# Output stages that take their unit of two chunks first, with the high part ahead of the square

**Trace summary.** How to read it: one execution, slowest core, us unless ns; L and a number is a source line. 1 busy time by engine, 2 the same in 40 slices (tenths; PEclk the granted TensorE clock), 3 DMA queues, 4 the chain that set the end, 5 groups by cost and what they waited for, 6 DMA issues and landing times.

```text
span 2474.9 us, 25723 instructions
## 1 busy us (share of the span) xinstructions
PE 2117.8 (86%) x9900; PEld 1533.2 (62%) x9900; DVE 932.6 (38%) x1123; ACT 653.3 (26%) x822; POOL 330.3 (13%) x348
## 2 busy tenths in 40 slices
PE   6997729777787738788788999999899999999997
PEld 5874613222232216676676788888688987888886
DVE  5429440000000025545446433343576425342433
ACT  4423111000000015344343322122322333221222
POOL 0000020000000001422404110010143301110110
PEclk9997869999999979989999999999899999999999
DMA  4220148999999962010010222222222222222220
GB/s 190 98 73 0 63 171 342 421 422 421 421 421 421 421 253 88 18 68 34 34 68 34 85 102 85 102 85 102 85 85 86 106 101 85 102 85 102 85 102 34
DMA packets 57479, 377.59 MB, mean 153 GB/s; under 512 B 8928, under 2 KB 9024, under 8 KB 13888
## 3 DMA queue, kind: packets, MB, share of 16 engines
q1 hardware_dynamic: 50544, 358.83, 37.1%
q0 software_dynamic: 6864, 17.76, 1.9%
HBM read 370.73 MB, written 15.26 MB: 156 GB/s over the span
## 4 chain that ended last, share of the span: by engine, by line
PE 61%; DMA 18%; DVE 9%; issue 4%; POOL 4%; ACT 4%; SPq 0%; POOLq 0%; ACTq 0%; DVEq 0%
PE bank L503 18%; PE bank L504 18%; PE bank L505 18%; DMA moe_w<-weights_in 16%; PE bank L720 2%; PE bank L697 2%; POOL q_dec L346 1%; POOL fx L2207 1%; DVE w_lo L1488 1%; POOL k_rot L2239 1%; PE bank L1023 1%; DVE tile L1605 1%; DVE u_lo L1845 1%; PE bank L618 1%; ACT w_hi L1082 0%
## 5 line engine op out<-in xcount | busy, mean ns | idle before, releaser
L503 PE MATMUL bank<-u_hi,w_hi 128*128 128x512 f32 x1216 | 488.7, 402 | 27.6 <-ACT fx L1314 17.4
L504 PE MATMUL bank<-u_lo,w_hi 128*128 128x512 f32 x1216 | 483.8, 398 | 0.0
L505 PE MATMUL bank<-u_hi,w_lo 128*128 128x512 f32 x1216 | 483.1, 397 | 0.0
L697 PE MATMUL bank<-moe_w,xe 128*64 128x512 f32 x1088 | 261.9, 629 | 89.2 <-DMA moe_w<-weights_in 88.1
L1488 DVE TENSOR_TENSOR w_lo<-raw,w_hi 128x2048 fp32r<-128x2048 f32 x80 | 193.9, 2425 | 298.0 <-ACT w_hi L1082 297.8
L503 PEld LDWEIGHTS bank<-u_hi,w_hi 128*128 128x128 f32 x1216 | 230.2, 189 | 90.4 <-ACT fx L1314 19.1
L504 PEld LDWEIGHTS bank<-u_lo,w_hi 128*128 128x128 f32 x1216 | 230.4, 190 | 56.1 <-issue 1.0
L505 PEld LDWEIGHTS bank<-u_hi,w_lo 128*128 128x128 f32 x1216 | 230.1, 189 | 56.6
L697 PEld LDWEIGHTS bank<-moe_w,xe 128*64 128x64 f32 x1088 | 90.8, 144 | 259.4 <-issue 259.3
L1082 ACT ACTIVATE w_hi<-raw 128x2048 fp32r<-128x2048 f32 x80 | 152.8, 1911 | 282.1 <-PE bank L505 281.4
L503 PE MATMUL bank<-w_hi,u_hi 128*128 128x256 f32 (+1 forms) x512 | 153.7, 300 | 12.4 <-DVE u_lo L1623 6.8
(11 more groups left out here) (400 smaller groups left out, 2704.7 us busy)
## 6 DMA issues: line engine op xcount, KB each, us to landing
moe_w<-weights_in SPq DMA_DIRECT2D x204, 1024.0 KB, 25.1
raw<-weights_in SPq DMA_DIRECT2D x128, 1024.0 KB, 4.8
y_pairs<-pair_rows POOLq DMA_DIRECT2D x4, 1024.0 KB, 8.0
par<-phase_in POOLq DMA_DIRECT2D x1, 2204.5 KB, 8.2
res<-x_in SPq DMA_DIRECT2D x1, 2048.0 KB, 7.9
token_rows<-xn POOLq DMA_DIRECT2D x1, 2048.0 KB, 8.8
v_rows<-vals SPq DMA_DIRECT2D x2, 1024.0 KB, 4.3
vals<-v_rows SPq DMA_DIRECT2D x2, 1024.0 KB, 7.8
```

What stands on the lines that cost most here:

```text
L503: nc.tensor.matmul(out_ap, a_hi, b_hi, start=first, stop=False)
L504: nc.tensor.matmul(out_ap, a_hi, b_lo, start=False, stop=False)
L505: return nc.tensor.matmul(out_ap, a_lo, b_hi, start=False, stop=last)
L697: mm = nc.tensor.matmul(bank[2 + j // 2][rows, :], xe[:, c, rows], moe_w[2 * j + b][:, w], start=c == 0, stop=c == KC - 1)
```

**Old kernel.**

| | us |
|---|---|
| median time of 3 runs | 2471.7 |
| time of the profiled execution | 2476.56 |
| its span in the trace | 2474.9 |
| PE busy in it | 2117.8 (86%) |
| DVE busy | 932.6 (38%) |
| ACT busy | 653.3 (26%) |
| POOL busy | 330.3 (13%) |

**Task.**

```python
h = h + mix
h = h + swiglu_ffn(rmsnorm(h, norm_ffn[layer]), ffn_w_in[layer], ffn_w_down[layer])

def swiglu_ffn(u, w_in, w_down):
    gate, up = jnp.split(u @ w_in, 2, axis=-1)
    return (jax.nn.silu(gate) * up) @ w_down      # hidden width 2816 = 22 chunks of 128

def rmsnorm(x, gain):
    xf = x.astype(jnp.float32)
    y = xf * lax.rsqrt(jnp.mean(xf * xf, axis=-1, keepdims=True) + NORM_EPS)
    return (y * gain.astype(jnp.float32)).astype(x.dtype)
```

**Modification.** A half of a stage now takes its short unit first: in stages of 10 chunks the units hold 2, 4 and 4 chunks, and the host lays the weights out to match. In `norm_rows` the high part of a row comes ahead of its square. In both row functions the split of the second unit of the second half now stands between the rows: on ScalarE ahead of the fourth row's work, on VectorE behind the fourth row's addition and ahead of its low part.

```diff
--- before.py
+++ after.py
@@ -804,22 +804,24 @@
 
             def out_rows(n0, n_chunks, source, ready=None, bank_free=None):
 
+                per_half = -(-n_chunks // 4)
+                lead = n_chunks - 4 * (per_half - 1)
                 for half in range(2):
-                    for q in range(-(-n_chunks // 4)):
-                        n = n0 + half * -(-n_chunks // 4) + q
+                    for q in range(per_half):
+                        n = n0 + half * per_half + q
                         unit_wait(n)
                         for d in range(4):
                             if bank_free is not None and half == 0 and q == 0:
                                 bank_free(d)
-                            for k in range(min(4, n_chunks - 4 * q)):
-                                c = 4 * q + k
+                            for k in range(4 if q else lead):
+                                c = lead + 4 * (q - 1) + k if q else k
                                 w = slice(k * 512 + d * P, k * 512 + d * P + P)
                                 if ready is not None and half == 0 and d == 0:
                                     ready(c)
                                 hi, lo = source(c)
                                 mm = product(bank[4 * half + d][:], w_hi[:, n % 2, w], w_lo[:, n % 2, w], hi, lo,
                                              c == 0, c == n_chunks - 1)
-                            if q == -(-n_chunks // 4) - 1 and d < 3:
+                            if q == per_half - 1 and d < 3:
                                 mm.then_inc(row_done, 1)
                         mm.then_inc(unit_used, 1)
 
@@ -1254,12 +1256,22 @@
 
             def norm_rows(k, n0, per_half, gains, from_added):
 
-                for half in range(2):
-                    for q in range(per_half):
-                        split(n0 + half * per_half + q + 1)
-                    for c in range(4 * half, 4 * half + 4):
-                        square(k, c, lambda c: act.wait_ge(h_added, from_added + c + 1))
-                        nc.scalar.activation(u_hi[:, c], hs[:, c], ACT.Copy, scale=gains[:, c:c + 1]).then_inc(u_hi_ready, 1)
+                def row(c):
+
+                    act.wait_ge(h_added, from_added + c + 1)
+                    nc.scalar.activation(u_hi[:, c], hs[:, c], ACT.Copy, scale=gains[:, c:c + 1]).then_inc(u_hi_ready, 1)
+                    square(k, c, lambda c: None)
+
+                for q in range(per_half):
+                    split(n0 + q + 1)
+                for c in range(3):
+                    row(c)
+                split(n0 + per_half + 1)
+                row(3)
+                for q in range(1, per_half):
+                    split(n0 + per_half + q + 1)
+                for c in range(4, KC):
+                    row(c)
 
             def root(k):
 
@@ -1827,23 +1839,37 @@
 
             def add_rows(n0, per_half, rows_from, k=None, gains=None):
 
-                for half in range(2):
-                    for q in range(per_half):
-                        n = n0 + half * per_half + q
-                        if n + 1 < N_UNITS:
-                            split(n + 1)
-                    for d in range(4):
-                        if d < 3:
-                            dve.wait_ge(row_done, rows_from + 3 * half + d + 1)
-                        else:
-                            dve.wait_ge(unit_used, n0 + (half + 1) * per_half)
-                        nc.vector.tensor_tensor(hs[:, 4 * half + d], bank[4 * half + d][:], hs[:, 4 * half + d], ALU.add) \
-                            .then_inc(h_added, 1)
-                        if k is not None:
-                            c = 4 * half + d
-                            dve.wait_ge(u_hi_ready, (2 + k) * KC + c + 1)
-                            nc.vector.scalar_tensor_tensor(u_lo[:, c], hs[:, c], gains[:, c:c + 1], u_hi[:, c].bitcast(F32),
-                                                           ALU.mult, ALU.subtract).then_inc(u_lo_ready, 1)
+                def add(c):
+
+                    half, d = c // 4, c % 4
+                    if d < 3:
+                        dve.wait_ge(row_done, rows_from + 3 * half + d + 1)
+                    else:
+                        dve.wait_ge(unit_used, n0 + (half + 1) * per_half)
+                    nc.vector.tensor_tensor(hs[:, c], bank[c][:], hs[:, c], ALU.add).then_inc(h_added, 1)
+
+                def low(c):
+
+                    if k is None:
+                        return
+                    dve.wait_ge(u_hi_ready, (2 + k) * KC + c + 1)
+                    nc.vector.scalar_tensor_tensor(u_lo[:, c], hs[:, c], gains[:, c:c + 1], u_hi[:, c].bitcast(F32),
+                                                   ALU.mult, ALU.subtract).then_inc(u_lo_ready, 1)
+
+                for q in range(per_half):
+                    split(n0 + q + 1)
+                for c in range(3):
+                    add(c)
+                    low(c)
+                add(3)
+                split(n0 + per_half + 1)
+                low(3)
+                for q in range(1, per_half):
+                    if n0 + per_half + q + 1 < N_UNITS:
+                        split(n0 + per_half + q + 1)
+                for c in range(4, KC):
+                    add(c)
+                    low(c)
 
             def inverse_root(k):
 
@@ -2289,7 +2315,8 @@
     k, n = w.shape
     short = -k % 512
     if short:
-        w = np.concatenate([w, np.zeros((short, n), w.dtype)])
+        lead = 512 - short
+        w = np.concatenate([w[:lead], np.zeros((short, n), w.dtype), w[lead:]])
     return w.reshape(-1, 4, P, n // 512, 512).transpose(3, 0, 2, 1, 4).reshape(-1, P, UNIT)
```

**Predicted.** TensorE was taken to bound the kernel where the change acts, except at two stalls. Removing these (12.8 us), plus below 1 us in each of two other norm stages, summed to about 13.5 us: 2458 us, range 2454 to 2464.

**Effect.** The edit hardly moved the run time (-0.49%).

The changed kernel takes 2463.37 us (median of 7 runs, 2457.14 to 2464.53) against 2472.23 us before (7 runs, 2469.92 to 2478.2). The ratio is 0.9951, with a 95% interval from 0.9935 to 0.9966: faster by about 12 us (8 to 16), with the medians 8.9 us apart. The times of one kernel spread by 7 to 8 us: three of the changed kernel's lie between 2457.1 and 2458.0 and four between 2463.4 and 2464.5. The execution traced after took 2457.42 us. The single stages are therefore read from the traces.

The account below looks back on a forecast made before the run.

Parts of the forecast that it names:

- The main cause: 10-chunk stage before the attention: TensorE idles of 2.74 and 4.94 us and their slow stretches go, 12.8 us gained.
- Two remedies, one for each stall: Same 10-chunk stage: shorter chain and rows every 2.8 us stop rows piling up; both stalls go, 12.8 us.
- The row chain: Rows of the 10-chunk stage before the attention: chain falls from 3.2 to about 2.65 us, the square's half microsecond removed.
- The split and the leading unit: Same stage, between halves: the split behind the third row is ready within the 5.6 us of the two-chunk leading unit.
- The other stages with norms: The other two stages with norms: gain below 1 us each, from the shorter chain.
- The last 10-chunk stage: 10-chunk stage at the end, without row chain: gains nothing; short leading units may bring waits of a few tenths of a microsecond.
- The strongest way to the other side: Both halves, both 10-chunk stages: 5.6 us leading unit too short; four stalls cost 23 us against 13.5, 2481 us; slower 0.01.

**Why the prediction held, and where a term was mis-sized.**

The prediction was 2458 us with a range of 2454 to 2464, from a gain of 13.5 us; the median came to 2463.37 us, near the upper end, and two of the seven runs lie above it. The medians are only 8.9 us apart. The traces put 14.5 us on the changed stages, so by them the gain was forecast 1 us too small; the interval of the timed ratio (8 to 16 us) holds both, the lowest times of the two kernels differ by 12.8 us and the highest by 13.7. Times of one kernel spread by 7 to 8 us from run to run, and that the median still fell inside the range, by 0.6 us, owes something to luck. What decides the spread was not tried.

**The main cause.** Two stalls of TensorE in the 10-chunk stage before the attention (the product of the first FFN's second part), and the stretches near half speed behind them, are gone. That stretch of the program took 362.91 us before and 349.36 after, 13.55 us less. Before, TensorE stood idle for 2.74 us in the second half, waiting for the weight split of that half's second unit (granted clock 0.53 over the next 6.7 us), and for 4.94 us at the end of the stage, waiting for GpSimd's sum of squares (0.50 over the next 4.0 us). After, it is busy for 69.91 of 70 us at a clock of 1.00. The first of the two was placed at the end of the first half in the prediction; it stands one unit of four chunks, about 11 us, later, but its cause, a split queued behind the late rows of the first half, is the one that was named.

**Two remedies, one for each stall.** A finished row of the product goes through a chain: VectorE adds it to the residual, ScalarE makes its high part, VectorE its low part. It was predicted that a shorter chain (the square moved behind the high part) and a slower arrival of rows (the short unit of two chunks first and not last) would together remove both stalls. With the row functions alone changed, the first stall went and 3.55 us of the second stayed; with the order of the units alone changed, the first stayed at 2.75 us and only 0.39 us of the second was left, in a wait for the last row's square. Each alone gave 8.4 us of the 13.55, and the two sums overlap: the shorter chain also cuts the second stall from 4.94 to 3.55 us, and with the new units the clock behind the first stall was 0.74 where it had been 0.53.

**The row chain.** Its time for one row was predicted to fall from 3.2 to about 2.65 us, by the square taken out of it. It fell to 2.15 us. This term was mis-sized: the low part on VectorE also fell, from between 1.24 and 1.29 us to 0.75, which the prediction left as it was. With the square behind the high part, GpSimd's sum of squares starts later and falls at most on the end of the low part. With the sum cut to 8 of 512 columns in the kernel before, the low part took 0.75 us with the square still ahead, and a row's chain 2.67 us. At 2.65 us too the chain would, by reckoning, have kept up with rows that come every 2.8 us, so the forecast did not depend on this.

**The split and the leading unit.** The change also lets the weight split of the second half's second unit run between the rows of the first half. It was predicted that this split would be ready within the 5.6 us of the leading unit, the one of two chunks. It is, with about 1.3 us to spare. With the split put back behind four rows TensorE waited 0.69 us and the stretch took 0.94 us more, at full clock. So this move is worth about 1 us of the 13.55, by one trace.

**The other stages with norms.** Below 1 us each was predicted, from the shorter chain; 0.65 and 0.62 us were measured (234.76 to 234.11 and 244.52 to 243.90). With the row functions alone changed they took 234.11 and 243.90 us, with the order of the units alone 234.75 and 244.52, so the gain comes with the row functions.

**The last 10-chunk stage.** The second part of the second FFN, which no norm follows, was predicted to gain nothing, with waits of a few tenths at its short leading units. It loses 0.33 us. The same 0.33 us appears in all three kernels that lead with the short unit, and in neither of the two that do not, so it comes with that order. The timeline of PE in the changed kernel at the end of this stage's first leading unit, and the split on DVE that belongs to the unit behind it:

```profile
2386.29 0.39 PE L505 MATMUL bank<-hid_hi,w_lo 128*128 128x512 f32 x1
2386.78 0.48 PE L503 MATMUL bank<-hid_hi,w_hi 128*128 128x512 f32 x1
2387.09 0.39 PE L504 MATMUL bank<-hid_lo,w_hi 128*128 128x512 f32 x1
...
2384.39 2.29 DVE L1500 TENSOR_TENSOR w_lo<-raw,w_hi 128x2048 fp32r<-128x2048 f32 x1 [1.12 <-ACT w_hi L1084]
```

The next unit's first matmul starts 0.49 us after the one before it, where others follow in 0.23, and the one behind it after 0.31: together 0.34 us lost. The unit's split ends at 2386.68 on VectorE, 0.1 us ahead of that matmul. The stage before the attention has the same at its first leading unit (0.48 us from 1699.77 to 1700.25), and its gain of 13.55 us is net of that. The strongest way to the other side, four stalls of nearly 3 us from too short a leading unit, did not happen: a third of a microsecond at the first leading unit of each stage is what became of it.

**What the trace shows beyond the change.** The two spans differ by 19.2 us. 3.22 us of that fell before the first changed stage, and 1.43 us between the attention's weighting and its output stage, where nothing was changed. In six traces, with the same code in both places, the first of these took 1348.49 to 1353.10 us. The second took 93.09 to 94.72 us: with only the split put back 94.72, like before (94.69), and with the order of the units alone 93.25, like the changed one (93.26), so it does not follow the change. What moves it was not tried. These are not gains of the change, and a comparison of the two spans alone would have given it 19 us.

**What to carry to other kernels.**

Where a stage hands its rows over to a chain on other engines, compare the pace at which rows come with the time of one row's chain: put the short unit first if the last one completes rows faster than the chain takes them, and put the work that others wait for ahead of the work that has time. A weight split that stands behind such a chain in program order is held up with it, even when its data is there. A stall of TensorE costs its own length and, where the granted clock is lower behind it, what that stretch loses, so price both from rows, and price a change by stretches between common events rather than by the spans of two runs.

**What the runs showed of the hardware that was not expected.**

A VectorE operation with two SBUF inputs (the low part) took 0.75 us alone, 1.02 us beside a GpSimd addition of 1.04 us and 1.24 to 1.29 us beside one of 1.26 to 1.31; in the changed kernel one that ran beside a longer sum took 1.78 us. VectorE's addition of a PSUM bank to an SBUF tile took 0.68 to 0.69 us with and without such a neighbour. The sum and the low part of one row in the kernel before, and of one in the changed kernel:

```profile
1766.64 1.27 POOL L2221 TENSOR_TENSOR sq_acc<-sq_acc,sq 128x512 f32<-128x512 f32 x1 [1.89 <-ACT sq L1253]
1767.21 1.25 DVE L1845 SCALAR_TENSOR_TENSOR u_lo<-hs,par,u_hi 128x512 fp32r<-128x512 f32 x1 [1.31 <-ACT u_hi L1262]
...
1726.12 2.26 POOL L2247 TENSOR_TENSOR sq_acc<-sq_acc,sq 128x512 f32<-128x512 f32 x1 [2.50 <-ACT sq L1255]
1727.15 1.78 DVE L1856 SCALAR_TENSOR_TENSOR u_lo<-hs,par,u_hi 128x512 fp32r<-128x512 f32 x1
```

The low part ends 0.55 us behind the sum in both, and 0.55 us also where the sum took 1.04 us. So it looks held until the sum is done, and not slowed by a share; that reading is argued from these times. The sum of 2.26 us had begun while VectorE still ran a weight split, which has two SBUF inputs too, up to 1727.23. The Trainium skill says of this, in "GPSIMD Engine Reference", section "Specifications", that GpSimd shares its SBUF interfaces with VectorE and contends with VectorE instructions that have two SBUF inputs; the runs agree.

The granted clock does not follow the length of an idle time alone. After 0.69 us (with the split put back) and 1.70 us (with the sum cut short) it stayed at 1.00; after 2.75 us (order of the units alone) it was 0.74 over 6.5 us and after 2.74 us (before) 0.53 over 6.7 us; after 3.55 us (row functions alone) it was 0.81 over a stretch of 6.0 us; after 4.94 us (before) it was 0.50 over 4.0 us. What decides between such cases was not tried.
